# Complex scan in eight chunks: four elementwise operations moved from VectorE to GpSimd, and the cosine taken in one activation

## What was changed

Two adds of `back` and two products of `forward` go from VectorE to GpSimd, with four semaphores for the handovers. The cosine was 1 - 2 sin^2(x / 2) in three activations; it becomes one sine of pi/2 - |x|, for which VectorE takes the absolute value of the angles in one more operation.

```diff
@@ -470,7 +470,11 @@
         ag_split = sem("ag_split")
         bc_loaded = [sem(f"bc_loaded{n}") for n in range(2)]
         whole = sem("whole")
+        backed = sem("backed")
+        summed = sem("summed")
         angles = sem("angles")
+        scanned = sem("scanned")
+        parts_turned = sem("parts_turned")
         maps_loaded = sem("maps_loaded")
         turned = sem("turned")
         states = sem("states")
@@ -501,7 +505,7 @@
         qss, qrs = small[:, 144:184], small[:, 184:224]
         snk = [small[:, 224 + 4 * n:228 + 4 * n] for n in range(2)]
         esk = [small[:, 232 + 4 * n:236 + 4 * n] for n in range(2)]
-        one_, round_ = small[:, 248:249], small[:, 249:250]
+        half_pi, round_ = small[:, 248:249], small[:, 249:250]
         rsx = small[:, 250:252]
         lamp = small[:, 256:384].rearrange("p (a n) -> p a n", n=64)
 
@@ -1383,11 +1387,7 @@
                     act.dma_start(flat(craw), c_pack[c * P:(c + 1) * P, :]).then_inc(maps_loaded, 16)
                     act.wait_ge(angles, c + 1)
                     nc.scalar.activation(rots[:, :, :], turn_a[:, :, :], ACT.Sin, scale=2 * math.pi)
-                    nc.scalar.activation(rotc[:, :, :], turn_a[:, :, :], ACT.Sin, scale=math.pi)
-                    act.drain()
-                    nc.scalar.activation(rotc[:, :, :], rotc[:, :, :], ACT.Square, scale=math.sqrt(2.0))
-                    act.drain()
-                    nc.scalar.activation(rotc[:, :, :], rotc[:, :, :], ACT.Identity, scale=-1.0, bias=one_)\
+                    nc.scalar.activation(rotc[:, :, :], turn_b[:, :, :], ACT.Sin, scale=-2 * math.pi, bias=half_pi)\
                       .then_inc(turned, 1)
                     if c + 1 < NCT:
                         if c:
@@ -2006,9 +2006,7 @@
                     nc.vector.tensor_tensor(sd[1][:, :, :], o[:, :, :], rotc[:, :, :], ALU.mult)
                     nc.vector.tensor_tensor(st[:, :, :], o[:, :, :], rots[:, :, :], ALU.mult)\
                       .then_inc(tp_read[STP[f"s{c}_im"] % 2], 1)
-                    dve.drain()
-                    nc.vector.tensor_tensor(sd[0][:, :, :], sd[0][:, :, :], st[:, :, :], ALU.add)
-                    nc.vector.tensor_tensor(sd[1][:, :, :], sd[1][:, :, :], sr[0][:, :, :], ALU.subtract)
+                    dve.drain().then_inc(backed, 1)
                 elif step == "angles":
 
                     c = at[0]
@@ -2020,28 +2018,28 @@
                         nc.vector.scalar_tensor_tensor(turn_a[:, j, :], iota[:, :], ssm[:, 4, s:s + 1],
                                                        turn_a[:, j, :], ALU.mult, ALU.subtract)
                     dve.drain()
-                    nc.vector.tensor_scalar(turn_a[:, :, :], turn_a[:, :, :], HALF_IN, -HALF_IN, ALU.min, ALU.max)\
-                      .then_inc(angles, 1)
+                    nc.vector.tensor_scalar(turn_a[:, :, :], turn_a[:, :, :], HALF_IN, -HALF_IN, ALU.min, ALU.max)
+                    dve.drain()
+                    nc.vector.scalar_tensor_tensor(turn_b[:, :, :], turn_a[:, :, :], -1.0, turn_a[:, :, :],
+                                                   ALU.mult, ALU.max).then_inc(angles, 1)
                 elif step == "scan":
 
                     c = at[0]
-                    dve.drain()
+                    dve.wait_ge(summed, c + 1)
                     for j, s in enumerate(range(4 * c, 4 * c + 4)):
                         for m in range(2):
                             nc.vector.tensor_tensor_scan(sr[m][:, j, :], ssm[:, 0, s:s + 1].to_broadcast([P, T]),
                                                          sd[m][:, j, :], 0.0, ALU.mult, ALU.add)
-                    dve.drain()
+                    dve.drain().then_inc(scanned, 1)
                 elif step == "forward":
 
                     c = at[0]
                     nc.vector.tensor_tensor(sd[0][:, :, :], sr[0][:, :, :], rotc[:, :, :], ALU.mult)
                     nc.vector.tensor_tensor(sd[1][:, :, :], sr[0][:, :, :], rots[:, :, :], ALU.mult)
-                    nc.vector.tensor_tensor(st[:, :, :], sr[1][:, :, :], rots[:, :, :], ALU.mult)
-                    dve.drain()
-                    nc.vector.tensor_tensor(sr[1][:, :, :], sr[1][:, :, :], rotc[:, :, :], ALU.mult)
                 elif step == "join":
                     c = at[0]
                     dve.drain()
+                    dve.wait_ge(parts_turned, c + 1)
                     nc.vector.tensor_tensor(sd[0][:, :, :], sd[0][:, :, :], st[:, :, :], ALU.subtract)
                     nc.vector.tensor_tensor(sd[1][:, :, :], sd[1][:, :, :], sr[1][:, :, :], ALU.add).then_inc(states, 1)
                 elif step == "ys":
@@ -2115,7 +2113,7 @@
                 nc.gpsimd.tensor_tensor(out, out, mhalf[:, 0:n], ALU.pow).then_inc(signal, 1)
 
             nc.gpsimd.memset(mhalf[:, :], -0.5)
-            nc.gpsimd.memset(one_, 1.0)
+            nc.gpsimd.memset(half_pi, math.pi / 2)
             nc.gpsimd.memset(round_, ROUND)
             nc.gpsimd.memset(ident[:, :], 0.0)
             pool.drain()
@@ -2216,6 +2214,19 @@
             nc.gpsimd.memset(flat(QP), 0.0)
             pool.wait_ge(q_squares, 1)
             roots(qrs, qss, 1.0 / 64, 40, q_roots)
+            for c in range(NCT):
+
+                hold(pool, backed, c + 1, passed)
+                nc.gpsimd.tensor_tensor(sd[0][:, :, :], sd[0][:, :, :], st[:, :, :], ALU.add)
+                nc.gpsimd.tensor_tensor(sd[1][:, :, :], sd[1][:, :, :], sr[0][:, :, :], ALU.subtract)
+                pool.drain().then_inc(summed, 1)
+
+                hold(pool, scanned, c + 1, passed)
+                nc.gpsimd.tensor_tensor(st[:, :, :], sr[1][:, :, :], rots[:, :, :], ALU.mult)
+                pool.drain()
+                nc.gpsimd.tensor_tensor(sr[1][:, :, :], sr[1][:, :, :], rotc[:, :, :], ALU.mult)\
+                  .then_inc(parts_turned, 1)
+
 
 
 def bucket_rows():
```

## What the kernel has to compute

```python
def s5_ssm(u, A_re, A_im, log_dt, B_re, B_im, C_re, C_im, D_skip):
    ...
    b_re = cf_re * bu_re - cf_im * bu_im
    b_im = cf_re * bu_im + cf_im * bu_re
    a_re = jnp.broadcast_to(ab_re, b_re.shape)
    a_im = jnp.broadcast_to(ab_im, b_im.shape)
    ...
    _, _, s_re, s_im = lax.associative_scan(combine, (a_re, a_im, b_re, b_im), axis=1)
    y = (jnp.einsum('blgp,ghp->blgh', s_re, C_re)
         - jnp.einsum('blgp,ghp->blgh', s_im, C_im)
         + D_skip * u)
```

## Where the time went without the edit

| | |
|---|---|
| median of 3 runs | 3377.65 us (3376.54 to 3383.23) |
| the profiled execution: its time, and its span | 3383.23 us, 3381.3 us |
| granted TensorE clock, mean of the span | 0.974 |
| TensorE busy | 3170.5 us (94%) |
| VectorE busy | 2023.5 us (60%) |
| ScalarE busy | 1544.3 us (46%) |
| GpSimd busy | 59.4 us (2%) |

### Profiler output for the unedited kernel

The page is one execution under the profiler, slowest core; times in us unless marked ns, Lnnn a source line. Parts: engine busy times, 40 slices in busy tenths (PEclk is TensorE's granted clock), DMA queues, the critical chain, the costliest instruction groups (busy, mean ns, idle before and its releaser), DMA issues.

```text
span 3381.3 us, 47415 instructions
## 1 busy us (share of the span) xinstructions
PE 3170.5 (94%) x17368; PEld 2750.1 (81%) x17368; DVE 2023.5 (60%) x2347; ACT 1544.3 (46%) x1982; POOL 59.4 (2%) x99
## 2 busy tenths in 40 slices
PE   7999898999999998988989999999997978889999
PEld 6898787888888887987877888888876877778997
DVE  5567755555555556577656555555555567886554
ACT  5554545544444444545455444444444454445443
POOL 0000000000000000000000000000001000000000
PEclk9999998999999999999989999999998998899999
DMA  6555463655555554544635555555553433334555
GB/s 237 198 176 173 133 210 114 210 190 187 186 191 187 189 185 147 193 150 140 204 130 195 188 191 186 190 188 187 187 169 129 137 102 116 122 122 149 183 175 180
DMA packets 158204, 577.01 MB, mean 171 GB/s; under 512 B 17409, under 2 KB 20145, under 8 KB 156401
## 3 DMA queue, kind: packets, MB, share of 16 engines
q1 hardware_dynamic: 151120, 549.52, 49.2%
q10 hardware_dynamic: 4800, 13.51, 1.1%
q0 software_dynamic: 2144, 12.02, 1.0%
HBM read 568.43 MB, written 6.55 MB: 170 GB/s over the span
## 4 chain that ended last, share of the span: by engine, by line
PE 76%; DVE 10%; ACT 4%; issue 4%; DVEq 3%; ACTq 1%; POOL 1%; POOLq 0%; DMA 0%
PE acc L612 19%; PE acc L613 19%; PE acc L614 19%; PE acc L620 5%; PE acc L622 5%; PE acc L623 5%; DVE lo L1445 2%; PE tp L631 1%; PE tp L664 1%; DVE sr L2031 1%; ACT hi L989 1%; ACT lg L1071 1%; DVEq L2009 0%; PE tp L742 0%; ACT ze L1310 0%
## 5 line engine op out<-in xcount | busy, mean ns | idle before, releaser
L1445 DVE TENSOR_TENSOR lo<-raw,hi 128x1024 fp32r<-128x1024 f32 x1040 | 1265.1, 1223 | 995.6 <-ACT hi L989 987.1
L989 ACT ACTIVATE hi<-raw 128x1024 fp32r<-128x1024 f32 x1040 | 1095.1, 1058 | 1324.8 <-PE acc L614 973.9
L612 PE MATMUL acc<-hi,xh 128*128 128x512 f32 (+2 forms) x2272 | 883.6, 389 | 3.1 <-issue 2.6
L613 PE MATMUL acc<-lo,xh 128*128 128x512 f32 (+2 forms) x2272 | 875.5, 385 | 0.0
L614 PE MATMUL acc<-hi,xl 128*128 128x512 f32 (+2 forms) x2272 | 875.3, 385 | 0.0
L620 PE MATMUL acc<-xh,hi 128*128 128x256 f32 x1664 | 490.0, 294 | 41.6 <-DVE lo L1445 41.2
L612 PEld LDWEIGHTS acc<-hi,xh 128*128 128x128 f32 x2272 | 428.5, 189 | 90.8 <-issue 6.2
L614 PEld LDWEIGHTS acc<-hi,xl 128*128 128x128 f32 x2272 | 428.4, 189 | 85.1
L613 PEld LDWEIGHTS acc<-lo,xh 128*128 128x128 f32 x2272 | 428.8, 189 | 82.3
L622 PE MATMUL acc<-xl,hi 128*128 128x256 f32 x1664 | 479.9, 288 | 0.0
L623 PE MATMUL acc<-xh,lo 128*128 128x256 f32 x1664 | 479.6, 288 | 0.0
(11 more groups left out here) (364 smaller groups left out, 2654.4 us busy)
## 6 DMA issues: line engine op xcount, KB each, us to landing
raw<-in_stream SPq DMA_DIRECT2D x1040, 512.0 KB, 3.4
gpost<-in_post_g POOLq DMA_DIRECT2D x6, 1024.0 KB, 5.0
bpad<-in_b_pad ACTq DMA_DIRECT2D x8, 512.0 KB, 4.8
row<-in_rows POOLq DMA_DIRECT2D x3, 896.0 KB, 8.6
toep_scratch<-toep ACTq DMA_DIRECT2D x1, 2304.0 KB, 8.0
y<-in_mem SPq DMA_DIRECT2D x1, 2048.0 KB, 8.1
h<-in_x ACTq DMA_DIRECT2D x1, 2048.0 KB, 14.5
mem_scratch<-memkv ACTq DMA_DIRECT2D x1, 2048.0 KB, 6.6
```

Source lines behind the costliest of these rows:

```text
L612: nc.tensor.matmul(o, ah, hi[s][:, k, 0:g.width], start=first, stop=False)
L613: nc.tensor.matmul(o, ah, lo[s][:, k, 0:g.width], start=False, stop=False)
L989: nc.scalar.activation(hi[s][:, :, :], raw[s][:, :, :], ACT.Copy).then_inc(hi_done, 1)
L1445: nc.vector.tensor_tensor(lo[s][:, :, :], raw[s][:, :, :], hi[s][:, :, :].bitcast(F32), ALU.subtract).then_inc(split_done, 1)
```

## Forecast, written ahead of the run

VectorE's fixed order of chunk work and weight splits, with ScalarE's angle work on the path, was taken to bound the chunks, not TensorE. 28 + 9.8 - 17.7 = 20 us, plus a few for handovers, gave about 3400 us, range 3348 to 3425.

## On the chip

Run time went up by 0.6%.

| | before | after |
|---|---|---|
| median | 3377.1 us | 3399.03 us |
| lowest to highest | 3375.87 to 3383.23 us | 3394.77 to 3402.12 us |
| span of the profiled execution | 3381.3 us | 3398.1 us |

The ratio is 1.006, with a 95% interval of 1.0043 to 1.0078: slower, by 21.9 us between the medians.

A forecast was written before the change was run, and what follows sets the result against it.

The forecast's parts named there:

- What bounds the stage: In the eight scan chunks VectorE's fixed order, 37 of 40 us busy, sets the pace; ScalarE's angle work counted as on the path.
- The exclusion: In the chunks VectorE and GpSimd shut each other out: 8.4 us replace 4.9, 28 us more; six chances in ten.
- The length of one operation on GpSimd: Each of four operations moved to GpSimd per chunk takes an estimated 2.1 us, 8.4 us per chunk.
- The handovers: Passing work between VectorE and GpSimd in the chunks adds a few us to the 20 us sum.
- the offload's term: Four operations per chunk moved from VectorE to GpSimd: 8.4 us replace 4.9, 28 us more over eight chunks.
- The cosine: Over eight chunks, ScalarE's way from the angles to the next split 17.7 us less, one added VectorE operation 9.8 more.
- The other side: GpSimd overlaps VectorE freely: chunks 47 us shorter less some 20 us of waits at the scan, about 3350 us; faster 0.34.

## Review

### Why the prediction came out, and where its terms were off

**The main cause.** The time rose by 21.9 us (ratio 1.006, 1.0043 to 1.0078) because VectorE operations with both operands in SBUF and GpSimd operations that read SBUF shut each other out for their whole length. The four offloaded operations took 1.22 us each on VectorE, and 2.35 us at the least on GpSimd, and for most of that time VectorE stood still inside an operation that had already started. With the offload alone the kernel took 3405.66 us against 3375.41; with the new cosine alone 3367.93. That it is the reads, and no wait for results, was shown by putting extra adds on GpSimd into the kernel before, on data that nobody else used in this stage: they cost 70.3 us, while fills at the same places, of about the same length, changed the time by 2.2 us, which is inside the uncertainty.

**What bounds the stage.** The prediction said that VectorE's fixed order sets the pace of the chunks, and counted what ScalarE does for the angles as lying on the same path. The runs fit this nearly one for one, though none of them changed ScalarE's work by itself. With the offload alone VectorE was busy 28.6 us more and the time rose by 30.3; with the extra GpSimd adds of the paragraph above 64.6 more and 70.3; with the new cosine alone VectorE had 9.7 more and ScalarE 16.8 less, and the time fell by 7.5. In the whole change VectorE had 36.6 more and ScalarE 17.0 less, a difference of 19.6, against 21.9 measured and 20.8 us less busy time of TensorE in the 500 us around the chunks.

**The exclusion.** The prediction gave six chances in ten to the two engines shutting each other out, against free overlap, since no row of the kernel before showed them side by side. Its range, 3348 to 3425 us, held both outcomes, so that the time fell inside it says little; the forecast of 3400 us says more. The profile of the kernel after settles it: a 0.28 us product of 128x128 became 2.22 us on average, and products of 1.22 us became 3.41 and 2.29. Where VectorE took one operand from PSUM, it ran its 1.22 us beside a GpSimd product of 2.35 (in another chunk 2.38), with neither stretched. The Trainium skill's "SBUF — State Buffer" (section "SBUF: two separate sides") names this case: a VectorE operation with two SBUF inputs, only against a GpSimd operation that reads SBUF, and whichever starts first has the shared ports for its whole length. The runs agree, with the extra adds stretching VectorE's operations (1.22 to 2.3 us) and the fills not (1.22 stays 1.22).

**The length of one operation on GpSimd.** This term was mis-sized. The prediction doubled a one-input select's pace and had 2.1 us for 1,024 elements; unopposed it took 2.35, that is 9.4 us per chunk and not 8.4. By the prediction's own way of counting, the four exchanged operations would have cost 8 x (9.4 - 4.9) = 36 us over the chunks, and the offload alone measured 30.3, where 28 had been put. So the length was too small, and the assumption that all of it lands on the path was too large: with the offload alone VectorE lost 39.1 us of work and was still busy 28.6 us more, so it stood for some 68 us of the 75 that GpSimd's 32 operations take by themselves at 2.35 us. The other 7 us or so fell where VectorE read PSUM or waited for something else. That the two errors nearly cancel is luck: the sum came closer than its terms.

**The handovers.** The prediction added a few us for them. No VectorE wait for GpSimd is in the profile: the scan has no idle time in front of it, and the first operation of `join` 0.7 us over eight chunks, as before. What this allowance stood for was not there; in the forecast it made up for most of what the offload's term lacked (28 against 30.3).

**The account of VectorE's busy time closes.** In the kernel after, the products and maps that share time with GpSimd gained 78.8 - 24.0 = 54.8 us, the splits 1272.0 - 1265.1 = 6.9 over the whole span, and two gated products of the attention branch that met the first chunk's adds 3.1 (4.6 + 3.4 before subtracting 2.4 + 2.5). Less 39.1 for the four operations that left, plus 9.8 for the absolute value, that is 35.5, against the 36.6 measured.

**The cosine.** Two activations less on ScalarE, 17.7 us, against one more operation on VectorE, 9.8, gave 7.9 us of gain by the prediction's terms. Alone it measured 7.5 us (ratio 0.9977, 0.9968 to 0.9986), so its sign and its size came out. That fits counting ScalarE's operations as lying on the path, though no run measured them apart from VectorE's added operation.

**The other side.** A gain to 3350 us needed GpSimd to overlap freely. It did not, in any chunk: VectorE's first product of `forward` took 3.39 us or more in all eight, where it had taken 1.22.

### What to carry to other kernels

Before elementwise work goes from VectorE to GpSimd, look at what VectorE does meanwhile: if it reads two tensors from SBUF and the moved work reads SBUF too, the two take turns, and here 1.22 us saved cost up to 2.35 us of standing still. In these runs GpSimd's work cost nothing beside VectorE operations with a PSUM operand, or where it only wrote. In a mixed change, time each half by itself: here a gain of 7.5 us lay hidden under a loss of 30.3.

### What the runs showed beyond that

- The time an engine is shut out counts as busy time of the operation that waits. VectorE went from 60% to 61% busy with less work, the first of GpSimd's two adds shows a mean of 3.3 us where 2.35 is its own, and no wait of VectorE for GpSimd is listed. Here the mean length of operations of a known shape gave it away.
- How long VectorE stands does not depend on its own operation's size: products of 128x128 and of 128x1024 both waited for GpSimd's operation to end (0.28 to 2.5 us in the longest cases, 1.22 to 3.4).
- Each engine can be the one that is held. GpSimd's adds that started 0.09 us behind a split took about 3.4 us, longer than 2.35 by about the split's remaining time.
- A GpSimd fill of 128x512 takes 0.53 us beside VectorE at full pace.
